# Rotary turn of the latent queries and key: a VectorE shuffle in place of TensorE products

**Profile.** The page is one execution under the profiler, slowest core; times in us unless marked ns, Lnnn a source line. Parts: engine busy times, 40 slices in busy tenths (PEclk is TensorE's granted clock), DMA queues, the critical chain, the costliest instruction groups (busy, mean ns, idle before and its releaser), DMA issues.

```text
span 2696.1 us, 40411 instructions
## 1 busy us (share of the span) xinstructions
PE 2679.8 (99%) x16347; PEld 2365.8 (88%) x16347; DVE 1568.2 (58%) x1705; ACT 1390.0 (52%) x1547; POOL 116.5 (4%) x146
## 2 busy tenths in 40 slices
PE   9999999999999999999999999999999999999999
PEld 7889999988888899998888889999888888999887
DVE  5457754664554586456545445666545545666644
ACT  5446674454544567645445445555445445655544
POOL 0000170000000004300000000000000000000000
PEclk9999999999999999999999999999999999999999
DMA  7556555465565555545556565445656555544653
GB/s 233 188 178 195 161 151 162 150 206 188 176 201 187 165 172 152 181 134 187 187 187 195 187 200 175 142 132 165 203 187 195 187 187 175 163 126 132 222 187 131
DMA packets 394891, 473.82 MB, mean 176 GB/s; under 512 B 28855, under 2 KB 360959, under 8 KB 394496
## 3 DMA queue, kind: packets, MB, share of 16 engines
q1 hardware_dynamic: 390334, 469.91, 55.1%
q10 hardware_dynamic: 4418, 1.90, 0.3%
HBM read 466.14 MB, written 5.64 MB: 175 GB/s over the span
## 4 chain that ended last, share of the span: by engine, by line
PE 92%; DVE 5%; ACT 1%; DVEq 1%; issue 1%; ACTq 0%
PE bank L353 28%; PE bank L355 28%; PE bank L354 28%; PE bank L829 1%; DVE w_lo L340 1%; DVE conv_acc L1788 1%; PE bank L495 1%; PE bank L1452 1%; PE bank L1428 1%; DVEq L1792 0%; DVEq L2592 0%; DVE part L2590 0%; DVE neg_max L2294 0%; PE bank L2237 0%; PE bank L2182 0%
## 5 line engine op out<-in xcount | busy, mean ns | idle before, releaser
L964 DVE TENSOR_TENSOR w_lo<-raw,w_hi 128x2048 fp32r<-128x2048 f32 x240 | 550.1, 2292 | 533.6 <-ACT w_hi L930 533.5
L353 PE MATMUL bank<-w_hi,xn_hi 128*128 128x512 f32 (+2 forms) x2144 | 783.9, 366 | 0.3
L355 PE MATMUL bank<-w_hi,xn_lo 128*128 128x512 f32 (+2 forms) x2144 | 776.4, 362 | 0.0
L354 PE MATMUL bank<-w_lo,xn_hi 128*128 128x512 f32 (+2 forms) x2144 | 776.0, 362 | 0.0
L930 ACT ACTIVATE w_hi<-raw 128x2048 fp32r<-128x2048 f32 x240 | 459.1, 1913 | 410.2 <-PE bank L355 410.2
L340 DVE TENSOR_TENSOR w_lo<-raw,w_hi 128x2048 fp32r<-128x2048 f32 (+2 forms) x190 | 412.3, 2171 | 201.1 <-ACT w_hi L334 200.7
L353 PEld LDWEIGHTS bank<-w_hi,xn_hi 128*128 128x128 f32 x2144 | 404.9, 189 | 62.5 <-issue 1.3
L355 PEld LDWEIGHTS bank<-w_hi,xn_lo 128*128 128x128 f32 x2144 | 404.8, 189 | 62.0
L354 PEld LDWEIGHTS bank<-w_lo,xn_hi 128*128 128x128 f32 x2144 | 405.2, 189 | 60.5 <-issue 0.5
L353 PE MATMUL bank<-xn_hi,w_hi 128*128 128x256 f32 (+1 forms) x1376 | 397.0, 289 | 1.3 <-DVE w_lo L340 1.3
L334 ACT ACTIVATE w_hi<-raw 128x2048 fp32r<-128x2048 f32 (+3 forms) x199 | 359.6, 1807 | 72.2 <-PE bank L355 69.9
(11 more groups left out here) (360 smaller groups left out, 2660.6 us busy)
## 6 DMA issues: line engine op xcount, KB each, us to landing
raw<-in_w_in SPq DMA_DIRECT2D x122, 1024.0 KB, 5.3
raw<-in_ffn_w_in SPq DMA_DIRECT2D x174, 512.0 KB, 4.7
raw<-in_ffn_w_out SPq DMA_DIRECT2D x44, 1024.0 KB, 5.0
raw<-in_ffn_w_gate SPq DMA_DIRECT2D x88, 512.0 KB, 4.0
raw<-in_ffn_w_up SPq DMA_DIRECT2D x88, 512.0 KB, 4.9
raw<-in_ffn_w_down SPq DMA_DIRECT2D x44, 1024.0 KB, 5.0
raw<-in_w_out SPq DMA_DIRECT2D x10, 1024.0 KB, 5.0
raw<-in_w_branch_b SPq DMA_DIRECT2D x8, 1024.0 KB, 9.5
```

The source lines that it names most:

```text
L353: pe.matmul(out, a_hi, b_hi, start=start, stop=False, skip_group_check=check)
L354: pe.matmul(out, a_hi, b_lo, start=False, stop=False, skip_group_check=check)
L355: return pe.matmul(out, a_lo, b_hi, start=False, stop=stop, skip_group_check=check)
L964: dve.tensor_tensor(w_lo[slot][:, :], raw[slot][:, :], w_hi[slot][:, :].bitcast(F32), ALU.subtract).then_inc(s_lo, 1)
```

**Timings so far.**

| | before |
|---|---|
| median of 3 runs | 2698.19 us (2697.89 to 2698.75) |
| the profiled execution's own time | 2697.87 us |
| its span in the trace | 2696.1 us |
| TensorE (PE) busy | 2679.8 us, 99% |
| VectorE (DVE) busy | 1568.2 us, 58% |
| ScalarE (ACT) busy | 1390.0 us, 52% |
| granted TensorE clock | 1.0 of full speed |
| chain that ended last | PE 92%, DVE 5%, ACT 1% |

**Computes.**

```python
def rope_tables(seq):
    pos = jnp.arange(seq, dtype=jnp.float32)
    inv = ROPE_THETA ** (-jnp.arange(0, MLA_ROPE, 2, dtype=jnp.float32) / MLA_ROPE)
    ang = pos[:, None] * inv[None, :]
    return jnp.cos(ang), jnp.sin(ang)

def apply_rope(t, cos, sin):
    t1, t2 = jnp.split(t, 2, axis=-1)
    return jnp.concatenate([t1 * cos - t2 * sin, t1 * sin + t2 * cos], axis=-1)

def mla_attention(h_cq, h_ckv, h_krope, q_norm, w_uq, kv_norm, w_ukv):
    cos, sin = rope_tables(S)
    q = jnp.einsum('bsr,rk->bsk', rms_norm(h_cq, q_norm), w_uq).reshape(B, S, 6, 64 + 32)
    q = jnp.concatenate([q[..., :64], apply_rope(q[..., 64:], cos[:, None], sin[:, None])], axis=-1)
    kv = jnp.einsum('bsr,rk->bsk', rms_norm(h_ckv, kv_norm), w_ukv).reshape(B, S, 6, 64 + 64)
    k_rope = apply_rope(h_krope, cos, sin)          # one for all heads
    k = jnp.concatenate([kv[..., :64], jnp.broadcast_to(k_rope[:, :, None, :], (B, S, 6, 32))], axis=-1)
    ...                                             # causal softmax of q k / sqrt(96), times kv[..., 64:]
```

**Change tried.** The matrix and the four products of the turn leave TensorE's program. VectorE takes the 32 turned partitions (64 to 95) of key or queries, swaps their halves of 16 by a `stream_shuffle` from SBUF into `turned`, and multiplies by sines whose first half carries the sign. The other two operations go over 32 partitions in place of 96. The place of the four turns in VectorE's program stays; the first waits for the key (and before its copy into `km` for the keys' copies), the others for the queries' copies. TensorE's pair 3 waits for ScalarE's copies of the values ahead of its scores, and its wait ahead of the values' products goes.

```diff
-    parts["sin"] = np.sin(ang)
-    turn = np.zeros((P, 96))
-    for m in range(64, 80):
-        turn[m + 16, m] = -1.0
-        turn[m, m + 16] = 1.0
-    parts["turn"] = turn
+    parts["sin"] = np.sin(ang) * np.where((j >= 64) & (j < 80), -1.0, 1.0)
...
         def pair_scores_pe(pe, l, p):
             pe.wait_ge(s_B, l * 16 + 2 * p)
+            if p == 3:
+                pe.wait_ge(s_upr, l * 8 + 8)
             if p >= 3:
                 pe.wait_ge(s_rope, l * 4 + p - 1)
...
             if p:
                 pe.wait_ge(s_L, l * 8 + p)
-            if p == 3:
-                pe.wait_ge(s_rope, l * 4 + 4)
...
-                if j == UKV + 1:
-                    turn = C["turn"][0:96, :]
-                    pe.wait_ge(s_upr, l * 8 + 8)
-                    pe.matmul(bank[3][0:96, 0:T], turn, kr[0:96, :], start=True, stop=True).then_inc(s_turn, 1)
-                    for i in range(3):
-                        pe.matmul(bank[TURN_BANK[1 + i]][0:96, :], turn, qm[0:96, 2 * i:2 * i + 2, :], start=True,
-                                  stop=True).then_inc(s_turn, 1)
...
-        TURN_BANK = (3, 4, 5, 7)
+        HALVES_SWAPPED = [(i + 16) % 32 for i in range(32)]
 
         def rope_dve(dve, l, i):
 
-            dve.wait_ge(s_turn, l * 4 + (i + 1))
-            m = 1 if i == 0 else 2
-            t = kr[0:96, :].unsqueeze(1) if i == 0 else qm[0:96, 2 * i - 2:2 * i, :]
-            src = pair[TURN_BANK[i]][0:96, 0:m, :]
-            dve.tensor_tensor(turned[0:96, 0:m, :], src, over(C["sin"], m)[0:96], ALU.mult)
-            dve.tensor_tensor(t, t, over(C["cos"], m)[0:96], ALU.mult)
+            if i == 0:
+                dve.wait_ge(s2_read, l * READ2 + (CKV + 1))
+            else:
+                dve.wait_ge(s_upr, l * 8 + i)
+            m, rot = 1 if i == 0 else 2, slice(64, 96)
+            t = kr[rot, :].unsqueeze(1) if i == 0 else qm[rot, 2 * i - 2:2 * i, :]
+            dve.stream_shuffle(turned[rot, 0:m, :], t, HALVES_SWAPPED)
             dve.drain()
-            ins = dve.tensor_tensor(t, t, turned[0:96, 0:m, :], ALU.add)
+            dve.tensor_tensor(turned[rot, 0:m, :], turned[rot, 0:m, :], over(C["sin"], m)[rot], ALU.mult)
+            dve.tensor_tensor(t, t, over(C["cos"], m)[rot], ALU.mult)
+            dve.drain()
+            ins = dve.tensor_tensor(t, t, turned[rot, 0:m, :], ALU.add)
             dve.drain()
             if i == 0:
+                dve.wait_ge(s_upr, l * 8 + 6)
                 ins = dve.tensor_copy(km[64:96, :, :], kr[64:96, :].unsqueeze(1).to_broadcast([32, 6, T]))
             ins.then_inc(s_rope, 1)
```

More of the change, by code:

```diff
@@ L2065, in build @@
         s_upr = sem("up_read")
-        s_turn = sem("turned_pe")
         s_rope = sem("rope_done")
```

**Effect.** The edit hardly moved the run time (-0.16%).

The changed kernel took 2693.99 us (median of 20 runs, 2693.13 to 2695.63), the kernel before in the same comparison 2698.53 us (20 runs, 2697.72 to 2700.32). The ratio is 0.9984 with a 95% interval of 0.9977 to 0.9990: 4.5 us faster, about 0.17%, which by the bound of 0.2% counts as the same, though the interval reaches over it. The profiled execution of the changed kernel took 2693.68 us with a span of 2691.9 us, 4.2 us less than before, at a granted clock of 1.0 as before. TensorE is busy 2675.0 us (4.8 us less), VectorE 1573.3 us (5.1 us more).

What follows compares the result with a forecast made beforehand. The prediction took TensorE to bound the kernel where the change acts: 6.0 us leave the chain, less about 0.3 us lost in all to VectorE's second turn, giving 2692.5 us, range 2691.6 to 2694.2.

Steps and rivals of the forecast that it cites:

- the 3.01 us a layer: On TensorE, the turn's four products hold the chain for 0.43 + 2.58 us in each of two layers; 6.0 us leave.
- The price of a shuffle: On VectorE, a shuffle takes 0.42 us for 256 and 0.69 us for 512 elements, plus about 0.1 us per drain or setup.
- fewer partitions save nothing: In VectorE's turn, going from 96 to 32 partitions should save nothing, if time goes by elements along a partition.
- pair 3's scores would meet VectorE's second turn almost exactly: Scores could begin at 1737.55, the second turn would end at about 1737.3 to 1737.6; loss 0 to 0.3 us a layer.
- the softmax would end before the transposes: Pair 3's probabilities end by 1747.3, at most 1.5 us later than before; its transposes would come at 1747.5.
- The loss of 0 to 0.3 us a layer: Where pair 3's scores wait for VectorE's second turn; about 0.3 us in all is taken off the 6.0 us gain.
- the likeliest side: Whole kernel faster by the 0.2% bound: 0.21% forecast, chance 0.58, against 0.39 the same and 0.03 slower.

**Why the prediction was right in its cause and short in its sum.**

The main cause of the measured outcome: the four products of the turn held TensorE for 3.0 us in each of the two layers, on the chain that sets the end, and they left it. With four idle products of the same shapes at the same place, and all else as changed, the kernel took 2698.7 us against 2698.24 us of the kernel before; without them it took 2693.99 us.

Point by point:

- **That the 3.01 us a layer stand on the chain and leave it** was right. TensorE reached pair 3's second scores 2.94 us earlier in the first layer and another 2.58 us in the second.
- **The price of a shuffle**, taken from the neighbours as 0.42 and 0.69 us plus about 0.1 us, was right: 0.45 and 0.72 to 0.74 us, with the drain and the mask's load some 0.1 us more. The Trainium skill (VectorE: DVE Perf Modes, The perf-mode tier table) has the shuffle in the 1x mode alone, at about 2400 ns for 2048 elements; a quarter of that is an estimate of 0.6 us for 512, and the trace's 0.73 us is somewhat above it.
- **That fewer partitions save nothing** was right: 0.68 us on 32 as on 96 partitions.
- **That pair 3's scores would meet VectorE's second turn almost exactly** was right in the first layer, where the turn ended at 1737.28 (forecast 1737.3 to 1737.6) and a little under 0.1 us was lost. In the second layer 0.43 us was lost. Making the first two shuffles twice made TensorE wait 1.2 us there in each layer, and the kernel took 2695.47 us. So VectorE now releases pair 3, and nothing is left to win from TensorE alone at this place.
- **That the softmax would end before the transposes** was right: it ended at 1746.97, and the transposes began at 1747.62.
- **The loss of 0 to 0.3 us a layer, "about 0.3 in all", was the term that failed in size.** The prediction took it off where pair 3's scores meet VectorE's second turn, and put any loss behind that at nothing. In the pair of traces the losses come to 1.8 us, most of them elsewhere. So the time came out 4.5 us less, not 5.7, and with it the likeliest side, faster by over 0.2%, was missed by under a microsecond; 2693.99 us lies near the upper end of the range. Two idle gaps of VectorE, 0.41 us by its instructions' records, make up about 0.75 us of the 1.8: 0.38 us of TensorE's time at the first layer's third merge, and most of the 0.43 us lost at the second layer's turn, where the gap stands in front of the copy of the key. The instructions that the change added to VectorE's program moved these two operations onto counts at which the gaps stand. This was shown from both sides: 28 empty instructions (drains that do no work) ahead took both gaps away from these operations (2693.12 us), and 12 empty instructions in the kernel before put one in front of the same merge, 0.38 us later for TensorE, with no shuffle in the program (2698.62 us).
- **The second part of the loss stays open**: 0.7 us in the two layers, for the most part where ScalarE waits for the first feed-forward weights behind the mixer. There the prediction had no term. ScalarE waited 6.3 us in both layers after the change and 6.0 and 5.8 us before, but 5.7 to 6.2 us in the runs with a padded stream, idle products or doubled shuffles. The wait follows neither the products nor the shuffles, and no run isolated it; it may differ from one execution to the next. The remaining 0.2 us or so are spread over the rest.

**What to carry to other kernels.**

Work taken off a bound engine brings its duration only as far as the next engine's slack: here 3.0 us of TensorE were exchanged for a start that VectorE now sets to within 0.1 us, so the slack should be read from the rows before the sum is made. When a forecast turns on some tenths of a microsecond, leave room for gaps that move when the number of instructions on an engine changes, even for operations far from the edit, and look for them in the trace before blaming the edit. An idle copy of the removed work is a clean test of what its removal brought.

**What the runs showed of the hardware.**

VectorE stood idle for 0.40 to 0.42 us (0.43 to 0.45 by the timeline) in front of some of its recorded instructions. Counted from 0, these were the 1605th, the 1733rd and the 2145th, and what stood there was a multiplication, a merge, a copy or a maximum. 1605 and 1733 are 128 apart. Not every run shows a gap at each of them: of the six traces three have one at the 1733rd, three at the 2145th, and at the 1605th only the run with 28 empty instructions has one. All the gaps found come right behind a drain.

It fits a fetch of the next stretch of instructions, but that is argued from the counts and not shown. The traces' DMA records bear on it: in each of the six a packet of 8192 bytes, marked as instructions, begins on DMA queue 14 when 1729 to 1734 of VectorE's recorded instructions have started. It began at 1855.67 us in the changed kernel and at 1817.69 us with the 28 empty instructions ahead, so it goes with VectorE's count and not with the time. Such a packet begins 0.7 to 3.1 us after the end of each of the seven gaps, so the gap is not the wait for that packet, and what VectorE waits for stays open.

The Trainium skill (Runtime: NRT & Kernel Launch, Instruction fetch mechanics) tells of instructions refilled in blocks of 256, with the fetch mostly hidden. If the gaps belong to such refills, this case differs: two of them were 128 apart, and each one that lay on the path cost TensorE 0.35 to 0.4 us.
